# Chunked attention in tiles of 512 tokens with its two pairs of heads staggered, more pairs of PSUM banks in the merges, and a first stage with four x buffers

### Which function is being tuned?

```python
mod = silu(cond) @ w_mod + b_mod                 # shift, scale, gate
h = rmsnorm(x, norm_g) * (1 + scale) + shift
u_a, gate_a, q, k, v, gate_b, g_low, m_a, m_b = split(h @ w_in)
y_a = s5_branch(u_a) * silu(gate_a)              # state space layer, GLU inside
g = log_sigmoid(g_low @ wg_up[d] + bg[d]) / 16   # forget gates, d = forward, backward
# gated linear attention, chunked, 4 heads, key width 64, value width 128, each direction:
#   b = cumsum(g) in a chunk; o = (causal(q e^b (k e^-b)^T)) v + (q e^b) S_chunk
#   S_next = e^(b_last) S + (k e^(b_last - b))^T v
y_b = headwise_rmsnorm(o_f + o_b) * silu(gate_b)
merged = sigmoid(m_a) * (y_a @ w_pa) + sigmoid(m_b) * (y_b @ w_pb)
x = x + gate * (merged @ w_o)
```

### What does the change do?

The attention works by tiles of 512 tokens. `pe_a`, `act_a` and `dve_a` are generators that make, per tile, the gate logits, the q and k projections, v in two pieces, the gates, and the transposed k; banks are 0 to 3 for q and k, 4 for the logits, 5 for v and the transposes. q and k are no longer copied to SBUF; DVE multiplies them out of PSUM, and the factor 0.125 of q moves into the bias `lnq` of an exponential. Buffers of the gates hold 512 instead of 2048 columns, and those of QE, KE, VT, KET, SH exist once per pair of heads. The first pair's tiles are run through (`drain(pe_a(l, 0))`); the second pair's are run with one quarter of a tile between two chunks of the first pair's recurrence; the first pair's output items have two chunks of the second pair's recurrence in each; the second pair's output items come last. In an item, the norm of the item before now stands between the next scores and the 16 products. A chunk of the recurrence writes both directions into one bank (bank 6 or 7 for the first pair, 7 alone for the second).

The merges use 3 pairs of banks in layer 0 and 4 in layer 1, with 4 buffers `SG`. The tables use banks 6 and 7 in place of 4 to 6: the second half of a table product shares bank 6 with the transposes and waits for ACT's copy of them, and the transposes wait for the copies of the product before.

In the front, x has four buffers and is loaded without a wait; `FRONT` takes the four tiles one after another with one table step between, and the modulation and `hT` come behind all four norms. `maskc` has 512 columns in place of 2048.

```diff
-    maskc = keep("maskc", T, BF16)
+    maskc = keep("maskc", 512, BF16)
+    lnq = keep("lnq", 1, F32)
...
-    XT = [r("xt%d" % i, 8 * 512, F32) for i in range(2)]
+    XT = [r("xt%d" % i, 8 * 512, F32) for i in range(NTT)]
...
-    SG = [r("sg%d" % i, 512, F32) for i in range(2)]
+    SG = [r("sg%d" % i, 512, F32) for i in range(4)]
...
-    LSP = [r("LSP%d" % d, T, F32) for d in range(2)]
...
+    LSP = [[r("LSP%d_%d" % (i, d), 512, F32) for d in range(2)] for i in range(2)]
+    CS = [r("CS%d" % d, 512, F32) for d in range(2)]
...
-        for n in range(NT):
+        g.memset(lnq[:], math.log(0.125))
+        for n in range(4):
...
     def sp_x(tt):
-        if tt >= 2:
-            sp.wait_ge(s_hT, 0, tt - 2)
         src = V(x_d, 8 * T, tt * 512, [[T, 8], [1, 512]])
-        s_xin[tt % 2].inc(sp.i.dma_start(out=V(XT[tt % 2], 4096, 0, [[512, 8], [1, 512]]), in_=src), tt)
+        s_xin[tt].inc(sp.i.dma_start(out=V(XT[tt], 4096, 0, [[512, 8], [1, 512]]), in_=src), tt)
 
...
-    FRONT = [("x", 0), ("x", 1), ("S", 2), ("pm", 0), ("n", 0), ("n", 1), ("S", 4), ("mod", 0), ("h", 0), ("h", 1), ("S", 3), ("x", 2), ("x", 3), ("S", 1),
-             ("n", 2), ("n", 3), ("h", 2), ("h", 3), ("S", 20), ("gate", 0)]
+    FRONT = [("x", 0), ("S", 1), ("n", 0), ("x", 1), ("S", 1), ("n", 1), ("S", 1), ("x", 2), ("S", 1), ("n", 2), ("x", 3), ("S", 1), ("n", 3), ("pm", 0), ("mod", 0), ("S", 1), ("h", 0),
+             ("S", 1), ("h", 1), ("S", 1), ("h", 2), ("S", 1), ("h", 3), ("S", 20), ("gate", 0)]
 
...
-                    act.wait_ge(s_tm, l, "Z", b, i)
                     if b >= 2:
                         act.wait_ge(s_tko[d], l, b - 2)
                     for h in range(2):
-                        ins = act.i.copy(V(t.Kb[d], 1920, h * 960 + i * 240, [[480, 2], [1, 240]], 0, 16), V(PS[4 + h], 512, 0, [[240, 2], [1, 240]], 0, 16))
+                        act.wait_ge(s_tm, l, "Z" if h else "Z0", b, i)
+                        ins = act.i.copy(V(t.Kb[d], 1920, h * 960 + i * 240, [[480, 2], [1, 240]], 0, 16), V(PS[7 - h], 512, 0, [[240, 2], [1, 240]], 0, 16))
                     s_ta.inc(ins, l, "K", b, i)
...
-                    if (b, i) != (0, 0):
-                        pe.wait_ge(s_ta, l, "stg", b if i else b - 1, 1 - i)
+                    if (b, i) == (0, 0):
+                        pe.wait_ge(s_tv, l, "K0", 1)
+                    else:
+                        pe.wait_ge(s_ta, l, "K", b if i else b - 1, 1 - i)
...
-                    if (b, i) == (0, 0):
-                        pe.wait_ge(s_tv, l, "K0", 1)
-                    else:
-                        pe.wait_ge(s_ta, l, "K", b if i else b - 1, 1 - i)
                     p0, m0 = i * 64, d * 16
                     for jl in range(4):
+                        if jl == 2:
+                            s_tm.inc(mm, l, "Z0", b, i)
+                            pe.wait_ge(s_ta, l, "stg", b, i)
                         for comp in range(2):
                             r0 = (jl * 2 + comp) * 256 + m0
                             o = d * 512 + comp * 256 + (jq * 4 + jl) * 16
-                            mm = pe.i.matmul(PS[4 + jl // 2][0:16, (jl % 2) * 240:(jl % 2 + 1) * 240], t.bbb[p0:p0 + 64, o:o + 16], t.GTc[d][p0:p0 + 64, r0:r0 + 240],
+                            mm = pe.i.matmul(PS[7 - jl // 2][0:16, (jl % 2) * 240:(jl % 2 + 1) * 240], t.bbb[p0:p0 + 64, o:o + 16], t.GTc[d][p0:p0 + 64, r0:r0 + 240],
                                              start=(comp == 0), stop=(comp == 1))
                     s_tm.inc(mm, l, "Z", b, i)
...
+    def pe_a(l, c):
+        def logits(d, tt):
+            o = d * 256 + c * 128
+            s_lgm.inc(pe.i.matmul(PS[4][:], wgu[0:16, o:o + 128], GL[0:16, tt * 512:(tt + 1) * 512], start=True, stop=True), l, c, d, tt)
+        def proj(which, tt, bank):
             wv = pe_w(which, l, c)
+            for kt in range(8):
+                mm = pe.i.matmul(PS[bank][:], wv[:, kt, :], hTs(kt, tt * 512, 512), start=(kt == 0), stop=(kt == 7))
+            s_qm.inc(mm, l, c, which, tt)
+        def vpair(n):
+            wv = pe_w("v", l, c)
+            for ni in range(2):
                 for kt in range(8):
+                    mm = pe.i.matmul(PS[5][:, ni * 256:(ni + 1) * 256], hTs(kt, (n + ni) * 128, 128), wv[:, kt, :], start=(kt == 0), stop=(kt == 7))
+            s_qm.inc(mm, l, c, "v", n + 1)
+        def ktrans(tt):
+            for d in range(2):
+                pe.wait_ge(s_lgv, l, c, d, tt, "KE")
+                for ni in range(4):
+                    n = tt * 4 + ni
+                    mm = pe.i.transpose(PSB[5][:, (d * 4 + ni) * 128:(d * 4 + ni + 1) * 128], KE[c][d][:, n * 128:(n + 1) * 128], ident_b[:])
+            s_ktm.inc(mm, l, c, tt)
+        pe.wait_ge(s_wgu, l)
+        for tt in range(NTT):
+            j = c * NTT + tt
+            qb = (j % 2) * 2
+            pe.wait_ge(s_gle, l, tt)
+            if j == 0:
+                pe.wait_ge(s_la, l, 3, 0)
             else:
+                p = before(c, tt, 1)
+                pe.wait_ge(s_lga, l, p[0], 1, p[1], "sp")
+            logits(0, tt)
+            if j < 2:
+                pe.wait_ge(s_gle, l, qb)
+            else:
+                p = before(c, tt, 2)
+                pe.wait_ge(s_lgv, l, p[0], 1, p[1], "QE")
+            proj("q", tt, qb)
+            pe.wait_ge(s_lga, l, c, 0, tt, "sp")
+            logits(1, tt)
+            if j < 2:
+                pe.wait_ge(s_gle, l, qb + 1)
+            else:
+                pe.wait_ge(s_lgv, l, p[0], 1, p[1], "KE")
+            proj("k", tt, qb + 1)
+            yield
+            if j == 0:
+                pe.wait_ge(s_la, l, 3, 1)
+            elif tt == 0:
+                pe.wait_ge(s_kte, l, 0, NTT - 1)
+            elif tt == 1:
+                pe.wait_ge(s_qe, l, c, "v", 3)
+            else:
+                pe.wait_ge(s_kte, l, c, tt - 2)
+            vpair(tt * 4)
+            yield
+            pe.wait_ge(s_qe, l, c, "v", tt * 4 + 1)
+            vpair(tt * 4 + 2)
+            yield
+            if tt >= 1:
+                pe.wait_ge(s_qe, l, c, "v", tt * 4 + 3)
+                ktrans(tt - 1)
+            yield
+        pe.wait_ge(s_kte, l, c, NTT - 2)
+        ktrans(NTT - 1)
+    def act_a(l, c):
+        a = act.i
         for tt in range(NTT):
+            j = c * NTT + tt
+            ls = LSP[j % 2]
+            for d in range(2):
+                if j >= 2:
+                    p = before(c, tt, 2)
+                    act.wait_ge(s_lgv, l, p[0], d, p[1], "QE")
+                s_lga.inc(act.on(a.activation(ls[d][:], PS[4][:], AF.Exp, bias=nbg[:, d * 2 + c: d * 2 + c + 1], scale=-1.0), s_lgm, l, c, d, tt), l, c, d, tt, "sp")
+            for d in range(2):
+                s_lga.inc(act.on(a.activation(ls[d][:], ls[d][:], AF.Ln, bias=ones_f[:, 0:1], scale=1.0), s_lga, l, c, d, tt, "sp"), l, c, d, tt, "ln")
+            yield
+            s_qe.inc(act.on(a.copy(VT[c][:, tt * 1024:tt * 1024 + 512], PS[5][:]), s_qm, l, c, "v", tt * 4 + 1), l, c, "v", tt * 4 + 1)
+            yield
+            s_qe.inc(act.on(a.copy(VT[c][:, tt * 1024 + 512:(tt + 1) * 1024], PS[5][:]), s_qm, l, c, "v", tt * 4 + 3), l, c, "v", tt * 4 + 3)
+            for d in range(2):
+                s_lga.inc(act.on(a.activation(ls[d][:], CS[d][:], AF.Exp, bias=lnq[:, 0:1], scale=-1.0 / 16.0), s_lgv, l, c, d, tt, "cs"), l, c, d, tt, "e1")
+            yield
+            for d in range(2):
+                act.wait_ge(s_lga, l, c, d, tt, "e1")
+                s_lga.inc(act.on(a.activation(CS[d][:], CS[d][:], AF.Exp, scale=1.0 / 16.0), s_lgv, l, c, d, tt, "tot"), l, c, d, tt, "e2")
+            yield
+        for d in range(2):
+            s_lga.inc(a.activation(EBL[c][d][:], TOT[c][d][:], AF.Exp, scale=-1.0 / 16.0), l, c, d, "ebl")
+    def dve_a(l, c):
+        v = dve.i
+        def ktevac(tt):
+            s_kte.inc(dve.on(v.tensor_copy(KET[c][:, tt * 1024:(tt + 1) * 1024], PSB[5][:, 0:1024]), s_ktm, l, c, tt), l, c, tt)
         for tt in range(NTT):
+            j = c * NTT + tt
+            qb = (j % 2) * 2
+            ls, t0 = LSP[j % 2], tt * 512
             for d in range(2):
+                if d == 0:
+                    li, ci, last = ls[d][:], CS[d][:], 127
+                else:
+                    li, ci, last = V(ls[d], 512, 511, [[-1, 512]]), V(CS[d], 512, 511, [[-1, 512]]), 0
+                dve.wait_ge(s_lga, l, c, d, tt, "ln")
+                if j >= 1:
+                    p = before(c, tt, 1)
+                    dve.wait_ge(s_lgv, l, p[0], d, p[1], "KE")
+                s_lgv.inc(v.tensor_tensor_scan(ci, maskc[:], li, 0.0, ALU.mult, ALU.add), l, c, d, tt, "cs")
             for d in range(2):
+                last = 127 if d == 0 else 0
+                s_lgv.inc(dve.on(v.tensor_copy(TOT[c][d][:, tt * 4:(tt + 1) * 4], V(CS[d], 512, last, [[128, 4]])), s_lgv, l, c, d, tt, "cs"), l, c, d, tt, "tot")
+            yield
+            dve.wait_ge(s_qm, l, c, "q", tt)
```

(69 more changed lines are left out.)

434 lines of the change are left out of this document (185 added, 249 removed).

### What did one profiled run look like?

The page is one execution under the profiler, slowest core; times in us unless marked ns, Lnnn a source line. Parts: engine busy times, 40 slices in busy tenths (PEclk is TensorE's granted clock), DMA queues, the critical chain, the costliest instruction groups (busy, mean ns, idle before and its releaser), DMA issues.

```text
span 1750.0 us, 20998 instructions; the slowest of 8 cores (1736.6 to 1750.0 us)
## 1 busy us (share of the span) xinstructions
PE 1218.8 (70%) x7648; PEld 658.6 (38%) x7648; DVE 987.3 (56%) x1357; ACT 651.6 (37%) x1045; POOL 137.2 (8%) x186
## 2 busy tenths in 40 slices
PE   0332398659478477689779938927928738999994
PEld 0111294334334343244334428404514424444441
DVE  5986927854542544489885723984164073225555
ACT  2344323444553544033222543344463453222222
POOL 3910010200000000200000000000000000000000
PEclk9655589879656656799898968968955855999997
DMA  9494397682010000536356969301310100129314
GB/s 164 75 165 98 79 194 132 78 121 34 1 28 1 5 21 14 61 69 136 68 84 138 222 152 111 68 9 55 42 31 7 25 25 1 19 37 214 57 48 145
DMA packets 171124, 132.68 MB, mean 76 GB/s; under 512 B 52432, under 2 KB 145168, under 8 KB 170768
## 3 DMA queue, kind: packets, MB, share of 16 engines
q1 hardware_dynamic: 84464, 90.34, 20.8%
q0 software_dynamic: 86560, 41.00, 20.6%
HBM read 132.76 MB, written 39.55 MB: 98 GB/s over the span
## 4 chain that ended last, share of the span: by engine, by line
PE 55%; DVE 24%; ACT 11%; issue 6%; DMA 2%; POOL 1%; SPq 1%; ACTq 0%; DVEq 0%; POOLq 0%
PE ps L1530 10%; PE ps L1143 6%; PE ps L1590 5%; PE ps L1532 5%; PE ps L994 4%; PE ps L1272 3%; PE ps L1472 3%; PE ps L1471 3%; PE ps L1284 3%; DVE CS L1357 2%; ACT hT L710 2%; PE ps L1222 2%; PE ps L1451 2%; DVE p L820 2%; PE ps L692 1%
## 5 line engine op out<-in xcount | busy, mean ns | idle before, releaser
L1530 PE MATMUL ps<-hT,wbf 128*128 128x512 bf16 x1024 | 258.2, 398 | 25.3 <-DMA wbf<-w_in 9.1
L1545 ACT ACTIVATE sg<-ps 128x512 f32<-128x512 f32 x128 | 76.4, 597 | 280.1 <-PE ps L1532 267.9
L1530 PEld LDWEIGHTS ps<-hT,wbf 128*128 128x128 bf16 x1024 | 101.2, 101 | 161.4 <-issue 57.0
L1357 DVE TENSOR_TENSOR_SCAN CS<-maskc,LSP 128x2048 f32<-128x2048 bf16 x8 | 35.4, 4421 | 158.2 <-ACT LSP L1335 158.2
L1590 PE MATMUL ps<-mg,wbf 128*128 128x512 bf16 x512 | 115.2, 387 | 6.6 <-DVE mg L1564 4.7
L1143 PE MATMUL ps<-hT,wbf 128*128 128x512 bf16 x512 | 111.0, 379 | 1.8 <-issue 1.8
L455 POOL DMA_DIRECT2D wbf<-w_in x42 | 37.0, 885 | 854.8 <-PE ps L1532 347.6
L1559 DVE TENSOR_TENSOR mg<-sg,ps 128x512 bf16<-128x512 f32 x64 | 43.8, 686 | 106.7 <-ACT sg L1545 105.3
L1513 DVE SCALAR_TENSOR_TENSOR ors<-ps,vecs,ors 128x512 f32<-128x512 f32 x32 | 24.0, 751 | 112.3 <-ACT ors L1493 112.3
L941 PE MATMUL ps<-GTc,bbb 64*16 64x240 bf16 x256 | 46.0, 341 | 54.0 <-DVE GTc L822 48.0
L1563 DVE TENSOR_TENSOR tAb<-sg,ps 128x512 f32<-128x512 f32 x64 | 43.9, 686 | 64.5 <-ACT sg L1545 63.0
(11 more groups left out here) (226 smaller groups left out, 2297.8 us busy)
## 6 DMA issues: line engine op xcount, KB each, us to landing
wbf<-w_in POOLq DMA_DIRECT2D x32, 512.0 KB, 9.8
wbf<-w_mod POOLq DMA_DIRECT2D x24, 512.0 KB, 19.0
xt<-x SPq DMA_DIRECT2D x4, 2048.0 KB, 25.6
tb_gt<-GTc SPq DMA_DIRECT2D x16, 512.0 KB, 4.0
tb_bt<-stg SPq DMA_DIRECT2D x32, 256.0 KB, 3.5
Bt<-tb_bt SPq DMA_DIRECT2D x2, 4096.0 KB, 17.8
GT<-tb_gt SPq DMA_DIRECT2D x16, 512.0 KB, 5.1
xo<-x SPq DMA_DIRECT2D x4, 2048.0 KB, 22.6
```

What stands on the lines that cost most here:

```text
L1357: s_lgv.inc(v.tensor_tensor_scan(cs, maskc[:], ls, 0.0, ALU.mult, ALU.add), l, c, d, "cs")
L1530: pe.i.matmul(b1[:], wm[:, kt, oc2 * 128:(oc2 + 1) * 128], hTs(kt, tt * 512, 512), start=(kt == 0), stop=(kt == 7))
L1545: s_ma.inc(act.i.activation(SG[q % 2][:], PS[(q % 2) * 2][:], AF.Sigmoid), l, part, b, oc2, tt)
```

### How long did it take before?

| | us |
|---|---|
| median of 3 runs (lowest, highest) | 1754.51 (1750.48, 1758.91) |
| the profiled execution | 1751.02 |
| its span on core 5, the slowest | 1750.0 |

### Did it help?

Run time went down by 4.8%.

The changed kernel takes **1668.6 us** (median of 4 runs, 1663.07 to 1675.85) against 1752.97 for the kernel before (4 runs, 1750.48 to 1758.91): a ratio of 0.952, 95% interval 0.950 to 0.955. The forecast was 1680, 75 us less; it became 84 less.

A forecast was written before the change was run, and what follows sets the result against it. No engine was taken as the attention's bound: stages take turns in a chain of waits. Attention -67, front -12, layer 0 merge +4 make -75 from 1751.0: 1676, or 1680 against the median; range 1630 to 1712.

The forecast's parts named there:

- second pair's tiles: Attention, with the first pair's recurrence between: latency chain of 15.4 us, four tiles 62 us, 68 with clock loss.
- first pair's items: Attention output with two chunks of the second pair's recurrence in each: 7.4 us per item, eight are 59 us.
- 3 us of hand-overs: Attention, per layer: hand-overs between the stretches, 3 us of the 219.5 us sum.
- Latency, not an engine: Second pair's tiles: each engine has about 10 us per tile, but a 15.4 us chain of waits sets the pace.
- My forecast for x_pair: Paired chunks: items at 5.75 us, 8.6 us less per layer; tile wait gone, 12 less; together 1628 us.
- a quarter of the full price: Second pair's tiles: half PE speed throughout would make 62 us into 85; a quarter taken, giving 68.
- that rival: Attention output items: denser items raise PE from 1.2 to 2.4 GHz, 68 us less in all, 1612; chance 0.12.
- The slower rival, cold projections: Attention tiles: single-bank waits hold PE at 1.2 GHz in the projections, 50 us more per layer, 1780; chance 0.05.
- Longer hand-overs (1705): Attention: steps in tile and item chains each 0.1 to 0.3 us longer, 12 us more per layer; chance 0.15.
- a front that gives nothing (1692): Front: no gain because block 7 lands late or stores queue behind x, 1692 us; chance 0.08.
- block 7: Front: modulation weight block issued only after PE reads block 0, behind the last norm; DVE stands about 6 us.
- The rule on tiling modes: Attention's 32 inserted chunks per layer: mode changes drain the array, two drains each at 0.11 us, 14 us later in all.

The follow-up runs named there:

- u_norm: Changed kernel with the norm's product put back directly behind its own item's 16 products; 1695.6 us, ratio 0.969.
- u_stag: Changed kernel with the second pair's tiles run through without the first pair's recurrence between them, its 16 chunks following; 1664.1 us, ratio 0.950.
- x_pair: Changed kernel plus PE making two chunks of the recurrence at once into one bank; 1654.1 us, ratio 0.946.
- u_front: Changed kernel with two x buffers, modulation ahead of the norms and the old order of table steps, short maskc kept; 1677.6 us, ratio 0.958.
- x_ord2: Changed kernel with each chunk's two 128-row products of an item together, its two 64-row ones behind, instead of alternating; 1638.2 us, ratio 0.935.

### Why was the prediction right, and where it was off?

- **Attention.** Predicted 33 us less per layer, measured 38.6. By stretches, predicted and measured on core 2: first pair's tiles 45 and 45.7 (10.2 us per tile, as summed); second pair's tiles 68, measured 66.2; first pair's items 59 + 1, measured 57.0; second pair's items 39 + 4.5, measured 46.0 (4.85 apart, as summed). With 3 us of hand-overs the total was 219.5 against 214.9.
- **The mis-sized term** is the first pair's item: 7.4 forecast, 6.82 measured. One item of the changed kernel, core 2:

```profile
530.18 0.43 PE L1427 MATMUL ps<-VT,KET 128*64 128x128 bf16 x4
...
530.54 1.03 PE L1502 MATMUL ps<-QE,KE 64*128 64x128 bf16 x8
...
531.18 1.29 DVE L1592 TENSOR_TENSOR Pm<-ps,mask 128x512 bf16<-128x512 f32 x2 [2.48 <-PE ps L1502]
...
533.13 0.42 PE L1427 MATMUL ps<-VT,KET 128*64 128x128 bf16 x4 [1.02 <-DVE Tst L1453]
533.49 0.29 PE L1537 MATMUL ps<-Pm,VT 128*128 128x128 bf16 x1
```

  The chain is the right one (undoing the norm's place lengthens it by 1.4), but a chunk takes 0.36 us on PE and not 0.45, the masks start 0.64 us behind the scores and not 0.86, and take 1.2 to 1.3 and not 1.4. With the start states' wait of 3.5 us on ACT where I had 1, these items still came out 3 us short. Of the 3 us of hand-overs 2.5 are found, at the head of the last stretch, which took 46.0 in place of 43.5.
- **What the parts gave.** The norm's move gave 15.7 us of the 38.6 per layer (u_norm), the stagger of the tiles nothing (u_stag). The rest, some 23 us, fits what the work by tiles took off the stretch up to the recurrence, 57.3 to 45.7 us for one pair, twice. That is an estimate: no run undid the work by tiles. The stagger in the items was not undone either; by the pieces it gains some 6 us per layer, an estimate too (46.0 for items without a recurrence and 17.3 for the recurrence alone, against 57.0).
- **"Latency, not an engine" in the second pair's tiles** held: taking the interleaving away changed nothing, and taking PE's own wait in it away did not shorten it. The chain of the prediction, 15.4 us through Exp, k, v, the states on DVE, their scalings on ACT and the next Exp, was measured at 14.8 (460.48 to 475.24). In it PE's stop of 2.9 us was a consequence. My forecast for x_pair took that stop for a link, against the prediction's own chain, and missed by some 30 us.
- **The clock.** The loss in these tiles was forecast as a quarter of the full price, 6 us; 0.84 was measured for the stretch, which is 1.2 GHz for a third of it, and how much of that lay on the chain no run shows. The item stretches stayed at 0.50 on every core of every run, also where items were 3.3 us apart: that rival is dead. The slower rival, cold projections, did not come in the first pair's tiles (0.95).
- **The other rivals.** Longer hand-overs (1705) and a front that gives nothing (1692) fall with the 214 us of attention and the 9.8 us of the front. Three signs were missed narrowly, all on the fast side: attention 214.1 where 215 to 225 was named, the item, and `pe_u` at 207.9 us where 209 to 215 was named.
- **Front.** Predicted 12 less (0 to 18): 9.8 by medians of the cores, 9 by the undone run, 16.4 by the slowest cores of the two profiled executions. DVE's waits in the front of core 2:

```profile
DVE modv L687 <- PE ps L667: 7.9, 1, 7.9
DVE xt L707 <- ACT rstd L704: 5.8, 4, 1.8
...
DVE modv L682 <- PE ps L667: 2.9, 1, 2.9
```

  Against the earlier trace rows the x wait is gone, the lag for the root is 5.8 (forecast 4), block 7 costs 2.9 (forecast 6), the end wait is 7.9 (6.9). The 2.5 us forecast for the short `maskc` do not show: u_front has it, and its front is 217.3 us against 217.7 before, with cores 11 us apart.
- **Merge of layer 0.** Predicted +4, measured +6.1 in the profiled execution and +3 to +7 over all runs. The forecast had the waits on ACT's copy at eight times 1.1 but partly hidden; they are nine with 7.4 us in all. In layer 1 nothing, as said. The 1.6 to 1.8 us less in the output projection behind the merge I had not seen, nor forecast the 1.0 us in the last one and the 2.4 us in the state space layers, which lie within what the medians of these stages vary by.
- **The rule on tiling modes** did not cost the 14 us more that I weighed: a chunk takes 0.36 us from its first product to the scores behind it, with its two changes of row count in it, less than the 0.45 of the sum. That the changes set the pitch of the 16 products is shown by x_ord2. The prediction saw the pitch in the row and let "the 3.5 us stay"; it was the cheapest gain in reach, 28 us for one moved loop.

### What carries over to other kernels?

Where no engine is full, write down the ring of hand-overs that returns to the same instruction, and price a stagger against running the two parts one after the other: here it hid nothing in the tiles. A wait that is freed is only worth something if it is a link of that ring; and where it becomes one long wait, look which products stand behind it, as those can come at half the clock. Inside one accumulation, group small products of the same row count.

### What did the runs show of the hardware?

- A change between products of 128 and 64 rows costs 0.11 us at a granted clock of 0.50, as much as a product of 128 columns; eight of the 16 changes taken away per item gave 14 us per layer (x_ord2).
- Behind a wait of 3.00 us seven products of 512 columns took 2.80 us, and behind one of 5.31 us eight took 3.59; behind a wait of 0.53 us eight took 1.90.
- The output items stayed at a granted clock of 0.50 in every run, also where PE was nearly full: 19.12 of 19.60 us in the second pair's items of x_ord2 (578.4 to 598.0 on core 4).
